# A bidirectional gated recurrence with its order of work changed: inflows scaled in PSUM, gate product taken last

### Which function is being tuned?

```python
def _chunk_gated_recurrence(q, k, v, g):          # per head; S is 128 x 128
    b = jnp.cumsum(g, axis=3)                     # inside a chunk
    q_in, k_in = q * jnp.exp(b), k * jnp.exp(-b)
    scores = jnp.where(mask, einsum(q_in, k_in), 0.0)
    o_intra = einsum(scores, v)
    d_state = einsum(k * jnp.exp(b_last - b), v)  # a chunk's inflow to the state
    decay = jnp.exp(b_last)
    # scan over chunks: o_n = q_n S ;  S = decay * S + d_state
    return o_intra + o_inter

def _hgrn2(q_raw, f_fwd_raw, f_bwd_raw, i_raw, g_raw, lb, norm_g):
    # f = lb + (1 - lb) * sigmoid(z);  k = (1 - lb) * sigmoid(-z);  g = log(f)   (lb is 0 in the first layer)
    o = recurrence(q, k_f, v, g_f) + flip(recurrence(flip(q), flip(k_b), flip(v), flip(g_b)))
    o = o * lax.rsqrt(jnp.mean(o * o, axis=-1, keepdims=True) + EPS) * norm_g
    return o * jax.nn.silu(g_raw)
```

### Which lines change?

In both layers the inflow stays in PSUM, scaled in place, and `carry` reads it there; GW is gone. In the first layer ScalarE still scales chunk by chunk, in two PSUM banks that alternate (PS0, PS5), while the gates have one bank (PS1) and TensorE projects them at the end of its step. In the second layer VectorE scales the whole inflow with one operation (one bank, PS5), and ScalarE's gate functions, which depend on each other, are put between its other operations. The log decays (EH) and the scales (PN) get a third buffer. VectorE's order is changed: the decay product comes ahead of the carries, the third and fourth carry stand together at the end. VectorE norms the output first, and GpSimd multiplies with the gate afterwards.

```diff
+        PN3 = mixT[:, 4:6, :].rearrange("p k t -> p (k t)").bitcast(F32)[:, 0:1040]
+        PN.append([PN3[:, j * 520:(j + 1) * 520].rearrange("p (n e) -> p n e", n=4) for j in range(2)])
+        EH.append(mixT[:, 4:6, :].rearrange("p k t -> p (k t)").bitcast(F32)[:, 1040:1552])
...
-        GW = scrf(21632, 512)
...
+        def f_bank(layer, u):
+            return PS[1] if layer == 0 else PS[u % 2]
+        def g_bank(layer, u):
+            return PS[5] if layer > 0 or u % 2 else PS[0]
...
-                if u >= 2:
+                if layer == 0 and u >= 1:
+                    e.wait_ge(*ev("hE", layer, u - 1))
+                elif u >= 2:
                     e.wait_ge(*ev("hE", layer, u - 2))
                 else:
-                    e.wait_ge(*ev("sev", layer, 44 + u))
-                proj(e, PS[u % 2], wslot(wi, d * KC * 256, 256), blk, (hd % 2) * 128).then_inc(
+                    e.wait_ge(*ev("sev", layer, 45 if layer == 0 else 44 + u))
+                proj(e, f_bank(layer, u), wslot(wi, d * KC * 256, 256), blk, (hd % 2) * 128).then_inc(
                     *tick("pe_hg", ("phF", layer, u), ("wfree", wi)))
...
-                if u >= 1:
-                    e.wait_ge(*ev("hGW", layer, u - 1))
+                if layer > 0 and u >= 1:
+                    e.wait_ge(*ev("hX", layer, u - 1))
+                elif u >= 2:
+                    e.wait_ge(*ev("hX", layer, u - 2))
+                elif layer > 0 or u == 1:
+                    e.wait_ge(*ev("ca2", layer, 3, 1))
                 else:
-                    e.wait_ge(*ev("ca2", layer, 3, 1))
+                    e.wait_ge(*ev("sev", layer, 44))
+                bank = g_bank(layer, u)
                 for c in range(4):
                     cs = slice(c * 128, (c + 1) * 128)
-                    last = e.matmul(PS[5][:, cs], KTs[u % 2][:, cs], vtm[:, blk * 4 + c, hd * 128:(hd + 1) * 128],
+                    last = e.matmul(bank[:, cs], KTs[u % 2][:, cs], vtm[:, blk * 4 + c, hd * 128:(hd + 1) * 128],
...
-                if s + 2 < NU:
+                if s + 2 < NU and layer > 0:
                     gate(s + 2)
...
+                if s + 2 < NU and layer == 0:
+                    gate(s + 2)
...
+                    elif u == 2:
+                        e.wait_ge(*ev("conv_end", layer))
+                    else:
+                        e.wait_ge(*ev("ctap", layer, 3, 1))
+                    src = f_bank(layer, u)[:].rearrange("p (n a t) -> p n a t", n=4, a=2)
+                    e.activation(out=mk_ap(H_, 0, [[HB, 4], [256, 2], [1, HB]]), in_=src, func=AF.Exp,
...
+                    e.activation(out=H_, in_=H_, func=AF.Ln, bias=1.0).then_inc(
...
+                    if u == 0:
+                        e.wait_ge(*ev("hones", layer))
+                    if u == 2:
+                        e.wait_ge(*ev("hones3", layer))
+                    if u >= 3:
+                        e.wait_ge(*ev("hdec", layer, u - 3))
+                        if layer > 0:
+                            e.wait_ge(*ev("hG", layer, u - 3))
+                        e.wait_ge(*ev("hZ", layer, u - 3))
+                dst = mk_ap(PN[u % 3][j].rearrange("p n e -> p (n e)"), 0, [[130, 4], [65, 2], [1, HB]])
...
             def inflow(u):
                 hd, d, blk, two = UNITS[u]
-                P_, N_ = PN[u % 2]
+                P_, N_ = PN[u % 3]
+                bank = g_bank(layer, u)
                 e.wait_ge(*ev("phG", layer, u))
                 for n in range(3 if ends(u) else 4):
                     c = corder(d)[n]
                     w_ = P_[:, c, 0:1] if d else N_[:, c, 128:129]
                     cs = slice(c * 128, (c + 1) * 128)
-                    if u >= 1 and not (n == 3 and ends(u - 1)):
-                        e.wait_ge(*ev("hS", layer, u - 1, n))
-                    e.activation(out=GW[:, cs], in_=PS[5][:, cs], func=AF.Copy, scale=w_).then_inc(
-                        *tick("act_hg", ("hG", layer, u, n), ("hGW", layer, u)))
+                    e.activation(out=bank[:, cs], in_=bank[:, cs], func=AF.Copy, scale=w_).then_inc(
+                        *tick("act_hg", ("hG", layer, u)))
...
-            def rstds(u):
-                e.wait_ge(*ev("phss", layer, u))
-                if prev_second2(u) is not None:
-                    e.wait_ge(*ev("hmix", layer, prev_second2(u)))
...
+            def rstds(u, part):
+                if part == 0:
+                    e.wait_ge(*ev("phss", layer, u))
+                    if prev_second2(u) is not None:
+                        e.wait_ge(*ev("ht", layer, prev_second2(u)))
...
             for s in range(NU + 4):
-                if 1 <= s <= NU:
-                    scales(s - 1)
-                if 2 <= s <= NU + 1:
-                    inflow(s - 2)
-                if s + 1 < NU:
-                    decay(s + 1)
-                if second(s - 4):
-                    rstds(s - 4)
+                now, new, end = 1 <= s <= NU, s + 1 < NU, second(s - 4)
+                if layer == 0:
+                    if now:
+                        scales(s - 1, 0)
+                        scales(s - 1, 1)
+                    if 2 <= s <= NU + 1:
+                        inflow(s - 2)
+                    if end:
+                        rstds(s - 4, 0)
+                        rstds(s - 4, 1)
+                    if second(s - 3):
+                        squares(s - 3)
+                    if new:
+                        gate(s + 1, 0)
+                        gate(s + 1, 1)
+                    if now:
+                        keys(s - 1)
+                    continue
+                if end:
+                    rstds(s - 4, 0)
+                if new:
+                    gate(s + 1, 0)
+                if end:
+                    rstds(s - 4, 1)
+                if now:
+                    scales(s - 1, 0)
+                if new:
+                    gate(s + 1, 1)
+                if now:
+                    scales(s - 1, 1)
+                if new:
+                    gate(s + 1, 2)
                 if second(s - 3):
                     squares(s - 3)
-                if 1 <= s <= NU:
+                if new:
+                    gate(s + 1, 3)
+                if now:
                     keys(s - 1)
...
+            def inflow(u):
+                hd, d, blk, two = UNITS[u]
+                P_, N_ = PN[u % 3]
+                w_ = P_[:, :, 0:1] if d else N_[:, :, 128:129]
+                g_ = g_bank(layer, u)[:].rearrange("p (n d) -> p n d", n=4)
+                e.wait_ge(*ev("phG", layer, u))
+                e.tensor_tensor(out=g_, in0=g_, in1=mk_ap(w_, 0, [[130, 4], [0, 128]]), op=ALU.mult).then_inc(
+                    *tick("dve_hg", ("hG", layer, u)))
...
+                g_ = g_bank(layer, u)[:, c * 128:(c + 1) * 128]
                 dst = Sin[u % 2][:, order[n + 1], :] if n < 3 else Sin[(u + 1) % 2][:, order[0], :]
-                e.wait_ge(*ev("hG", layer, u, n))
+                e.wait_ge(*ev("hG", layer, u))
                 if n == 0 and starts(u):
-                    e.tensor_copy(out=dst, in_=GW[:, cs]).then_inc(*tick("dve_hg", ("hS", layer, u, n), ("hX", layer, u)))
+                    e.tensor_copy(out=dst, in_=g_).then_inc(*tick("dve_hg", ("hS", layer, u, n), ("hX", layer, u)))
                     return
...
-                e.scalar_tensor_tensor(out=dst, in0=Sin[u % 2][:, c, :], scalar=dec[u % 2][:, c:c + 1], in1=GW[:, cs],
+                e.scalar_tensor_tensor(out=dst, in0=Sin[u % 2][:, c, :], scalar=dec[u % 2][:, c:c + 1], in1=g_,
                                        op0=ALU.mult, op1=ALU.add).then_inc(
...
-                e.wait_ge(*ev("ht", layer, u))
-                e.scalar_tensor_tensor(out=mixT[:, hd, blkslice(blk)], in0=PS[6 + u % 2][:], scalar=hgn, in1=hrs[u % 2],
+                e.wait_ge(*ev("hrstd", layer, u))
+                e.scalar_tensor_tensor(out=hrs[u % 2], in0=PS[6 + u % 2][:], scalar=hgn, in1=hrs[u % 2],
                                        op0=ALU.mult, op1=ALU.mult).then_inc(
...
                 if old:
                     mask(s - 2)
+                if old and layer > 0:
+                    inflow(s - 2)
                 if now:
                     key(s - 1)
-                if old:
+                if old and layer > 0:
                     carry(s - 2, 0)
                 if now:
                     query(s - 1)
+                    decays(s - 1)
+                if old and layer == 0:
+                    carry(s - 2, 0)
+                if new:
+                    scan(s, 1)
                 if old:
                     carry(s - 2, 1)
                 if new:
-                    scan(s, 1)
+                    scan(s, 0)
                 if old:
                     carry(s - 2, 2)
-                if new:
-                    scan(s, 0)
-                if old:
                     carry(s - 2, 3)
-                if now:
-                    decays(s - 1)
                 if second(s - 4):
```

(85 more changed lines are left out.)

### What did one profiled run look like?

How to read it: one execution, slowest core, us unless ns; L and a number is a source line. 1 busy time by engine, 2 the same in 40 slices (tenths; PEclk the granted TensorE clock), 3 DMA queues, 4 the chain that set the end, 5 groups by cost and what they waited for, 6 DMA issues and landing times.

```text
span 2087.9 us, 30315 instructions; the slowest of 8 cores (2066.8 to 2087.9 us)
## 1 busy us (share of the span) xinstructions
PE 1878.7 (90%) x9932; PEld 912.6 (44%) x9932; DVE 880.9 (42%) x1522; ACT 834.2 (40%) x1668; POOL 236.5 (11%) x242
## 2 busy tenths in 40 slices
PE   5799877688999999999999978868899999999996
PEld 4344444344444444444444444434444444444444
DVE  5213999666541211311131388866545111122212
ACT  5137777466321101311123799965633110023202
POOL 0000233200011100110000022330001110011100
PEclk9899988799999999999999988869999999999998
DMA  7633001302056665667544300103204657466762
GB/s 205 136 79 41 2 1 22 86 25 42 1 69 74 81 83 68 107 75 96 73 104 83 41 1 2 21 4 107 42 1 66 77 72 94 57 100 96 114 83 81
DMA packets 183528, 136.40 MB, mean 65 GB/s; under 512 B 4432, under 2 KB 168528, under 8 KB 183376
## 3 DMA queue, kind: packets, MB, share of 16 engines
q0 software_dynamic: 165952, 89.14, 33.6%
q1 hardware_dynamic: 17424, 45.32, 7.0%
HBM read 198.29 MB, written 16.78 MB: 103 GB/s over the span
## 4 chain that ended last, share of the span: by engine, by line
PE 71%; DMA 7%; ACT 7%; issue 6%; DVE 5%; POOL 1%; SPq 1%; ACTq 0%; DVEq 0%; POOLq 0%
PE ps L303 38%; PE ps L669 15%; PE ps L618 5%; PE ps L418 3%; DMA WB<-w_down 2%; DMA WB<-w_in 2%; DVE BIG L1224 2%; PE ps L483 2%; ACT BIG L913 2%; DMA WB<-w_gate_up 2%; PE ps L382 1%; PE ps L484 1%; ACT BIG L893 1%; PE ps L468 1%; PE ps L529 1%
## 5 line engine op out<-in xcount | busy, mean ns | idle before, releaser
L303 PE MATMUL ps<-hT,WB 128*128 128x512 bf16 x4480 | 1022.7, 389 | 37.8 <-DMA WB<-w_in 19.8
L303 PEld LDWEIGHTS ps<-hT,WB 128*128 128x128 bf16 x4480 | 443.5, 100 | 579.5 <-issue 92.6
L952 ACT ACTIVATE BIG<-ps 128x512 f32<-128x512 f32 x176 | 104.4, 597 | 620.4 <-PE ps L303 620.3
L1286 DVE TENSOR_TENSOR BIG<-BIG,ps 128x512 bf16<-128x512 f32 x176 | 120.8, 686 | 460.7 <-PE ps L303 456.6
L669 PE MATMUL ps<-BIG,WB 128*128 128x512 bf16 x1408 | 304.5, 379 | 5.1 <-DMA WB<-w_down 4.0
L669 PEld LDWEIGHTS ps<-BIG,WB 128*128 128x128 bf16 x1408 | 137.5, 98 | 172.2 <-issue 7.0
L1331 POOL DMA_DIRECT2D WB<-w_gate_up x88 | 76.9, 878 | 715.0 <-PE ps L303 456.3
L1302 DVE TENSOR_TENSOR xT<-xT,ps 128x512 f32<-128x512 f32 x64 | 44.0, 687 | 265.7 <-PE ps L669 265.7
L618 PE MATMUL ps<-BIG,WB 128*128 128x512 bf16 x512 | 115.1, 387 | 5.8 <-DVE BIG L1114 5.8
L706 ACT ACTIVATE BIG<-xT 128x512 bf16<-128x512 f32 x128 | 74.6, 623 | 113.4 <-DVE xT L1302 70.0
L1347 POOL TENSOR_TENSOR BIG<-BIG 128x384 bf16<-128x384 f32 (+1 forms) x64 | 75.8, 1185 | 281.1 <-DVE BIG L1224 239.3
(11 more groups left out here) (119 smaller groups left out, 1726.1 us busy)
## 6 DMA issues: line engine op xcount, KB each, us to landing
WB<-w_gate_up POOLq DMA_DIRECT2D x88, 512.0 KB, 8.8
WB<-w_down POOLq DMA_DIRECT2D x16, 1408.0 KB, 11.9
WB<-w_in POOLq DMA_DIRECT2D x18, 512.0 KB, 7.5
BIG<-BIG SPq DMA_DIRECT2D x64, 129.8 KB, 2.5
BIG<-x SPq DMA_DIRECT2D x16, 512.0 KB, 6.4
spill<-xT SPq DMA_DIRECT2D x8, 1024.0 KB, 13.3
xT<-spill SPq DMA_DIRECT2D x8, 1024.0 KB, 14.2
out<-BIG SPq DMA_DIRECT2D x16, 512.0 KB, 2.7
```

What stands on the lines that cost most here:

```text
L303: last = e.matmul(bank[0:n, :], wap[:, kc, c0:c0 + n], hT[:, kc, blkslice(blk)], start=kc == 0, stop=kc == KC - 1)
L952: e.activation(out=SIL[gi % 2], in_=PS[(gi % 2) * 2][:], func=AF.Silu).then_inc(*tick("act_ffn", ("fsil", layer, gi)))
L1286: e.tensor_tensor(out=actT[:, j, b2 * 512:(b2 + 1) * 512], in0=SIL[gi % 2], in1=PS[(gi % 2) * 2 + 1][:], op=ALU.mult).then_inc(*tick("dve_ ...
```

### How fast was the old version?

| what | value |
|---|---|
| time, median of 3 runs | 2096.27 us (2090.73 to 2112.95) |
| profiled execution | 2089.39 us, span of its slowest core 2087.9 us |
| busy share: PE, DVE, ACT, POOL | 90%, 42%, 40%, 11% |
| L303, projections, PE | 1022.7 us, 389 ns each |
| L1224, `carry`, DVE | 105.3 us, 470 ns each |
| L913, inflow scaling, ACT | 68.2 us, 366 ns each |
| L1347, states, POOL | 75.8 us, 1185 ns each |

### What happened to the run time?

The kernel now needs 0.71% less time.

The changed kernel takes 2083.27 us and the kernel before 2094.18 us, medians over all 16 executions of each. In some executions of either kernel half of the cores or all of them show a lower granted clock and the time is some per cent longer; these are left out of the ratios, intervals and stage times from here on, and where that leaves a single execution, its time stands without an interval. So compared, the ratio is 0.9929 (95% interval 0.9903 to 0.9956), or 15 us less. The forecast was 34 us less.

The account below looks back on a forecast made before the run. It took VectorE to bound layer 0's recurrence and ScalarE layer 1's, near 5.8 us a unit. Gains of 18 and 16 us sum to 34: 2096 - 34 = 2062 us, 2035 to 2098 in 8 of 10 cases.

Parts of the forecast that it names:

- 18 us for the first layer: Layer 0 recurrence: 35 us freed on VectorE, about half returning; 18 us taken as the gain.
- 16 for the second: Layer 1 recurrence: limit moves from ScalarE to VectorE, giving 0.5 x 32 = 16 us.
- a gain of over 1%: Whole kernel: faster by over 1%, chance 0.66; within 1%, 0.24; slower by over 1%, 0.10.
- its carries and decay product are no longer held up by GpSimd: Layer 0, VectorE: frees up to 0.7 us in 32 units and at least 0.8 more in 16, 35 us.
- the third buffer in one clause: Third buffers for gates and scales remove waits on GpSimd; no size given.
- a new overlap with VectorE's keys: Layer 0: GpSimd's gate product, now after the norm, overlaps the next key or query; helps return about half of 35 us.
- lose the inflows: Layer 1: ScalarE loses the scaling of inflows, at most 1.4 us a unit.
- VectorE's new operation: Layer 1: one 128x512 PSUM operation, about 0.68 us, partly paid for by shorter port waits.
- the forecast's limit: Layer 1: VectorE replaces ScalarE as the limit, at about 5.3 us a unit.
- The way to the slower side: Single banks put TensorE's 8-matmul gate in series at its lower clock: 0.3 us in 64 units, about 2115 us.

### Why the direction was right and the size was not

**What set the measured outcome.** The change shortened the two recurrences by 31 us (20 in the first layer, 11 in the second) and lengthened the attention behind them, counted from VectorE's last norm, by 16 us, which leaves 15. The largest part of the 16 us is a late weight load. GpSimd issues the load of the attention's value weights behind its last operation of the recurrence; the change made that operation follow VectorE's last norm, so the load started 0.8 us after TensorE had begun the attention and no longer 1.3 us before. It then ran beside a reload of several MB and took 13.8 us in place of 10.6. With this one load started earlier, and nothing else altered, the attention took 118.6 and 120.9 us in place of 127.1 and 127.3, and the changed kernel 2056.55 us in place of 2073.57 (the two profiled executions). The same edit in the kernel before shortened its attention by 4.1 and 1.2 us, so about 10 of the 16 us are the load. The other 6 remain with the load early in both kernels. Of these, 1.2 us in each layer is VectorE's clearing of the attention's buffers, which starts behind GpSimd's last product, 2.29 us after the last norm in place of 1.13. The rest goes with TensorE's granted clock, 0.96 and 0.91 over 40 us of the attention in place of 1.00. On the one core whose clock stayed at 1.00 there in the second layer, the attention took 118.0 us, 1.2 more than in the kernel before, and on the seven others, all at 0.91, 120.8 or 120.9. Why the clock fell on those stays open.

**The step that failed: the sum ended at the recurrence.** The forecast added 18 us for the first layer and 16 for the second and had no term for what starts next; the recurrences gave nearly these 34 us (31), and the attention took 16 back. So it held a gain of over 1% for the likeliest, at 0.66, and the gain was 0.7%. The trace before held the warning: TensorE already waited 4.4 and 3.3 us for this load, and GpSimd, whose order of work was to change, issues it. An operation moved behind another one at the end of a queue moves all that this queue does next.

**Layer 0: the amount was right by luck, the reason was not.** The forecast was 18 us, and 20 were measured. It was forecast that VectorE gains time because its carries and decay product are no longer held up by GpSimd. They are not: 0.33 and 0.16 us after. Yet the new order on VectorE alone, in the kernel before, freed them likewise (0.33 and 0.16 us) and made the first layer's 31 steps 12 us longer (189.9 us against 177.7). VectorE's busy time did not set the step; chains through GpSimd did. Late carries make GpSimd's states late, and for those waited ScalarE's scales (21.7 us of waits in a stretch of 120 us, with VectorE's order alone) and, through the gate's product, VectorE's norm (21.9 us). The third buffer of scales removes the first wait: with two buffers the changed kernel's first layer took 181.8 us for the 31 steps in place of 162.4. The norm ahead of the gate's product removes the second: with the product first again they took 176.9 us. Both recurrences together took 408 us in the kernel before, 428 with VectorE's order alone, 409 in the changed kernel with two buffers, 418 in the changed kernel with the product first, and 377 with the whole change. The forecast had named the third buffer in one clause without a price, and the order of norm and product only as a cost, a new overlap with VectorE's keys. That cost is real and small (a key takes 0.81 us in place of 0.68); what the order saves, about 2.1 us of idle VectorE in each output step, was missed.

**Layer 1: mis-sized, 11 us in place of 16.** ScalarE did lose the inflows (busy 76% of the stretch after 91%), and VectorE's new operation cost 0.69 us as forecast. But the limit did not move to VectorE at 5.3 us a unit: VectorE was busy for 86% of the stretch, and a step took 5.9 us. The reciprocal root was put at the head of ScalarE's step, and there ScalarE waited for TensorE's sum of squares, which comes behind the scores; the scales, and with them the next scores, started late. With the root behind the scales that wait was gone (8.2 us in a stretch of 120 before), the 31 steps took 168.3 us in place of 182.3, or 5.4 us a step, and VectorE was busy for 94%. So the root's place was worth 14 us, more than the whole shortfall, and with it mended the forecast's limit came out.

**The way to the slower side** that was named, TensorE's gates in series at its lower clock, did not come: the granted clock rose from 0.86 to 0.93 of full speed in layer 0 and from 0.82 to 0.85 in layer 1.

### What carries over to other kernels?

When an operation is moved to the end of an engine's work, look at what that engine's queue does next, loads for the next stage above all, and add their delay to the sum. A busy engine in a software pipeline is not yet the limit: before a price is put on freed time, follow the loop of releases from one step to the next, and ask for each buffer in it which engine must have finished before it is written again. The parts of a reordering need not add up: here one part alone cost 20 us of recurrence, the change without either of two other parts gained nothing or lost 10 us, and the whole gained 31.

### What did the runs show of the hardware?

VectorE's carry with both 128x128 inputs in SBUF took 1.07 us beside a GpSimd product that reads SBUF and 0.33 us otherwise, while with one input in PSUM it averaged 0.33 us, and the 47 of 224 carries that overlapped a GpSimd product (core 0) took 0.35 us at most. The Trainium skill, page "SBUF — State Buffer", section "Who interferes with whom", says that a VectorE instruction with two SBUF inputs contends with a GpSimd instruction that reads SBUF, and that one with at most one does not, outside the two-port modes; these numbers agree.

GpSimd gained too, which had not been expected: its 128x512 state product took 1.24 us in the kernel before and 1.05 us in the changed one.

The 512 KB load of weights took 10.6 us when it was issued 1.1 us ahead of SyncE's loads, 13.8 us when issued 0.1 us ahead of them, and 7.0 us well ahead of them (the DMA view of the changed kernel with the early load).

TensorE's granted clock and the time of a stage went together between the cores of one execution: in the second layer of the changed kernel with the early load, the attention took 118.0 us on the core whose clock was 1.00 over 40 us of it, and 120.8 or 120.9 us on the others (0.91 each).
